# Delta rule: the first group's steps run on into the second group, v is turned back by VectorE, and HGRN's second gates come sooner

**Profiler page.** One profiled execution on the slowest core, in us unless ns is written; L12 is line 12 of the kernel. 1 busy time (PEld: TensorE's weight loads), 2 busy tenths in 40 slices (PEclk: granted clock), 3 DMA queues, 4 the chain that ended last, 5 costly groups with the idle time before them and its releaser, 6 DMA issues.

```text
span 2793.3 us, 38799 instructions
## 1 busy us (share of the span) xinstructions
PE 2750.5 (98%) x12767; PEld 2289.0 (82%) x12767; DVE 1252.4 (45%) x2621; ACT 1379.1 (49%) x1843; POOL 2339.7 (84%) x1831
## 2 busy tenths in 40 slices
PE   9999999999999899999999999999999999999998
PEld 7888888888888788888888887878878888888886
DVE  5232234224662555756746465545353323233234
ACT  4444444444444565655755545555445444444444
POOL 8988898888888676877867787878789999999997
PEclk9999999999999999999999999999999999999999
DMA  8555555555565444545445455544645555555553
GB/s 286 194 186 184 185 193 192 181 185 175 172 228 184 144 147 155 170 156 173 152 158 166 151 179 184 181 166 151 198 160 195 186 197 190 194 196 190 197 188 131
DMA packets 284353, 502.66 MB, mean 180 GB/s; under 512 B 18021, under 2 KB 68662, under 8 KB 283190
## 3 DMA queue, kind: packets, MB, share of 16 engines
q1 hardware_dynamic: 275606, 482.55, 52.6%
q10 hardware_dynamic: 8608, 18.24, 1.8%
HBM read 498.61 MB, written 2.12 MB: 179 GB/s over the span
## 4 chain that ended last, share of the span: by engine, by line
POOL 54%; PE 24%; issue 21%; POOLq 1%; DVE 0%; DVEq 0%; ACT 0%
POOL wlo L440 54%; PE acc L496 8%; PE acc L498 8%; PE acc L497 8%; POOLq L438 0%; POOLq L435 0%; DVE x_sb L2417 0%; POOLq L440 0%; DVE big L2393 0%; DVE kv L1865 0%; DVEq L165 0%; ACT small L1470 0%; DVE small L2384 0%; POOL eps_sb L434 0%; DVE small L2410 0%
## 5 line engine op out<-in xcount | busy, mean ns | idle before, releaser
L440 POOL TENSOR_TENSOR wlo<-raw,whi 128x512 fp32r<-128x512 f32 x1824 | 2339.2, 1316 | 436.5 <-ACT whi L1072 421.4
L1072 ACT ACTIVATE whi<-raw 128x1024 fp32r<-128x1024 f32 x910 | 958.4, 1060 | 1043.5 <-PE acc L498 998.1
L496 PE MATMUL acc<-whi,a_lo 128*128 128x512 f32 x2528 | 1000.4, 396 | 3.3 <-POOL wlo L440 2.4
L498 PE MATMUL acc<-whi,a_hi 128*128 128x512 f32 x2528 | 985.9, 390 | 0.0
L497 PE MATMUL acc<-wlo,a_hi 128*128 128x512 f32 x2528 | 985.4, 390 | 0.0
L496 PEld LDWEIGHTS acc<-whi,a_lo 128*128 128x128 f32 x2528 | 475.8, 188 | 103.7 <-POOL wlo L440 4.6
L498 PEld LDWEIGHTS acc<-whi,a_hi 128*128 128x128 f32 x2528 | 475.3, 188 | 99.9
L497 PEld LDWEIGHTS acc<-wlo,a_hi 128*128 128x128 f32 x2528 | 475.8, 188 | 97.1 <-issue 1.4
L496 PE MATMUL acc<-whi,b_lo 128*128 128x512 f32 x928 | 365.7, 394 | 0.0
L498 PE MATMUL acc<-whi,b_hi 128*128 128x512 f32 x928 | 361.4, 389 | 0.0
L497 PE MATMUL acc<-wlo,b_hi 128*128 128x512 f32 x928 | 361.2, 389 | 0.0
(11 more groups left out here) (307 smaller groups left out, 1969.0 us busy)
## 6 DMA issues: line engine op xcount, KB each, us to landing
raw<-in_w_in_ret SPq DMA_DIRECT2D x176, 512.0 KB, 4.4
raw<-in_w_in_gdn SPq DMA_DIRECT2D x176, 512.0 KB, 4.4
raw<-in_w_out SPq DMA_DIRECT2D x160, 512.0 KB, 4.5
raw<-in_w_mlp_in SPq DMA_DIRECT2D x128, 512.0 KB, 4.4
raw<-in_w_mlp_out SPq DMA_DIRECT2D x128, 512.0 KB, 4.5
raw<-in_w_in SPq DMA_DIRECT2D x80, 512.0 KB, 4.5
raw<-in_w_mem_kv SPq DMA_DIRECT2D x63, 512.0 KB, 4.8
cb<-log_decays ACTq DMA_DIRECT2D x6, 512.0 KB, 3.9
```

The lines of the kernel that those rows point to most:

```text
L440: part = pool.tensor_tensor(wlo[q % 4][:, c], raw_half[:, c], whi[q % 4][:, c].bitcast(f32), ALU.subtract)
L496: pe.matmul(dst, l, w_h, start=start and block == 0, stop=False)
L498: mm = pe.matmul(dst, h, w_h, start=False, stop=stop and block == KB - 1)
L1072: act.activation(whi[q % 4][:, :], raw[j][:, (q % 2) * HALF:(q % 2 + 1) * HALF], ACT.Copy).then_inc(hi_ready, 1)
```

**Old kernel.**

| what | value |
| --- | --- |
| time, median of 3 | 2792.7 us |
| the profiled execution: its own time | 2795.12 us |
| its span in the profile | 2793.3 us |
| TensorE matmuls busy | 2750.5 us (98%) |
| GpSimd busy | 2339.7 us (84%) |
| ScalarE busy | 1379.1 us (49%) |
| VectorE busy | 1252.4 us (45%) |
| mean granted TensorE clock | 0.996 of full speed |

**Reference program.**

```python
def gdn_branch(x, w_in, conv_w, a_log, dt_bias, norm_g):
    h = x @ w_in                                     # q, k, v, mq, z, a, b
    qkv = causal_conv_silu(h[..., :CONV_CH], conv_w) # 12 q/k heads, 24 v heads of 128
    ...
    o = gated_delta_rule(q, k, v, g, beta)           # triangular solves in chunks
    o = o * lax.rsqrt(jnp.mean(jnp.square(o), -1, keepdims=True) + NORM_EPS) * norm_g
    return o, mq, z

def hgrn2_mixer(q, f_pre, i, g, lb, norm_w):
    sig = jax.nn.sigmoid(f_pre)
    f = lbh + (1.0 - lbh) * sig
    k = (1.0 - lbh) * (1.0 - sig)
    o = hgrn2_chunk_scan(q, k, i, jnp.log(f))
    ...
```

**Change tried.** The first group's steps no longer stand two to a sub-block. They stand one to a sub-block in its unit of z and run on through the second group's units (`begun`, `first_places`); from the second group on everything else stands as before. VectorE's stream is put in another order for the second group to suit. The four transposes by TensorE that turn each tile of v back after its convolution (`gdn_v_back`, 8 for a group) are dropped, and VectorE makes them in 32 x 32 squares (`turn_v`) between the levels' steps. The product with the state for q (`qs`) moves one step later, and several fills change banks. In HGRN the second group's gates (ScalarE) and its second turn (TensorE) move by one or two sub-blocks.

```diff
     ("gdn", GROUPS, [
-        ["q", "kk", "rep"] + [f"p{s}" for s in LEVELS[3:]] + ["vn0", "qs"],
-        ["k", "kn", "ss", "va"] + [f"n{s}" for s in LEVELS[3:]] + ["o0", "o1"],
-        ["qk", "va2", "st", "vn1", "ba"],
-        ["vb", "vb2", "ks", "bb"],
+        ["q", "kk", "rep"] + [f"p{s}" for s in LEVELS[3:]] + ["vn0"],
+        ["k", "kn", "ss", "va"] + [f"n{s}" for s in LEVELS[3:]],
+        ["qk", "va2", "st", "ks", "vn1", "ba"],
+        ["vb", "vb2", "o0", "qs", "o1", "bb"],
     ]),
...
                 turn_natural("gdn", ("va", "vb"), g, n1)
-            def gdn_v_back(g, t):
-                pe.wait_ge(s["silu_done"], 3 * g + 3)
-                dst, done = take("gdn", ("va2", "vb2")[t], g)
-                for k in range(4):
-                    tr = pe.transpose(dst[:, k * P:(k + 1) * P], sq[:, k * SEQ + t * P:k * SEQ + (t + 1) * P], ident)
-                tr.then_inc(done, 1)
             def per_head(step, g, lhs, rhs):
...
                 mm.then_inc(done, 1)
+            def from_state(step, off, g):
+                dst, done = take("gdn", step, g)
+                for h in range(2):
+                    at = off + h * SEQ + P
+                    mm = pe.matmul(dst[:, h * SEQ:(h + 1) * SEQ], cv[:, at:at + P], st[:, h * SEQ:(h + 1) * SEQ],
+                                   start=True, stop=True)
+                mm.then_inc(done, 1)
             def gdn_run(g, n):
...
                     in_place("gdn", "n64", g)
+                    in_place("gdn", "va2", g)
+                    in_place("gdn", "vb2", g)
                     per_head("vn0", g, lambda hh: head(0, xi, hh), n1[:, 0:COL])
...
                     in_place("gdn", "st", g)
-                    for step, off in (("ks", COL), ("qs", 0)):
-                        dst, done = take("gdn", step, g)
-                        for h in range(2):
-                            at = off + h * SEQ + P
-                            mm = pe.matmul(dst[:, h * SEQ:(h + 1) * SEQ], cv[:, at:at + P], st[:, h * SEQ:(h + 1) * SEQ],
-                                           start=True, stop=True)
-                        mm.then_inc(done, 1)
+                    from_state("ks", COL, g)
                 if n == 3:
+                    from_state("qs", 0, g)
                     in_place("gdn", "ks", g)
...
                     mm.then_inc(done, 1)
-            def layer(m, w, b0, steps, phase, att, first_steps, placing, count, last_steps=None):
+            def layer(m, w, b0, steps, phase, att, first_steps, placing, count, last_steps=None, spread_first=False):
+                def begun(g, q):
+                    if spread_first and isinstance(g, int) and g == 0:
+                        at = q - 24
+                        steps(0, 17 + at if at < 14 else 19 + at)
+                    else:
+                        steps(g, q)
                 def body(g, pair, first=False):
...
                         if not first:
-                            steps(g - 1, 40 + q)
+                            begun(g - 1, 40 + q)
                         steps(g, 8 + q)
                     def in_z(q):
-                        steps(g - 1, 48 + q)
+                        begun(g - 1, 48 + q)
                         steps(g, 16 + q)
                     def in_first_z(q):
-                        steps(g, 16 + 2 * q)
-                        steps(g, 17 + 2 * q)
+                        if spread_first:
+                            begun(g, 24 + q)
+                        else:
+                            steps(g, 16 + 2 * q)
+                            steps(g, 17 + 2 * q)
                     if first:
...
                     else:
-                        wide(at, pair, wq - 1, 4 * b - 1, lambda q: steps(g - 1, 32 + q))
+                        wide(at, pair, wq - 1, 4 * b - 1, lambda q: begun(g - 1, 32 + q))
                         wide(at + 1, 1 - pair, wq, 4 * b, in_v)
...
                     gdn_level_n(g, 3 + (q - 24) // 2)
-                if q in (24, 26):
-                    gdn_v_back(g, (q - 24) // 2)
                 if q in range(33, 38):
...
                     gdn_sums()
-            layer(U_GDN, W_GDN, B_L1, gdn_steps, "gdn", "att1", gate_steps, "x1", 3)
+            layer(U_GDN, W_GDN, B_L1, gdn_steps, "gdn", "att1", gate_steps, "x1", 3, spread_first=True)
             def hgrn_steps(g, q):
-                if q in (-1, 3):
-                    hgrn_turn(g, (q + 1) // 4)
+                if q == -1:
+                    hgrn_turn(g, 0)
+                if q == 3 + g:
+                    hgrn_turn(g, 1)
                 if q == 6:
...
                 root(n, 226, small[:, 218:226], 8, 1.0 / P)
-            def layer(m, w, b0, steps, phase, att, first_steps=None, after=None, last_steps=lambda q: None):
+            def layer(m, w, b0, steps, phase, att, first_steps=None, after=None, last_steps=lambda q: None,
+                      spread_first=False):
+                def first_places(at):
+                    if at < 4:
+                        return (16 + at,)
+                    if at < 16:
+                        return (17 + at,)
+                    if at < 22:
+                        return (19 + at,)
+                    return {22: (41, 42), 23: ()}.get(at, (24 + at,))
                 def body(g, pair, first=False):
...
                     before = m if isinstance(g, int) and g == 1 else at - 4
+                    def begun(q):
+                        if spread_first and isinstance(g, int) and g == 1:
+                            for n in first_places(q - 24):
+                                steps(0, n, before, 1 - pair)
+                        else:
+                            steps(g - 1, q, before, 1 - pair)
                     def in_qk(q):
...
                             z_out(phase, 0, m + 2, 0)
-                        steps(g - 1, 32 + q, before, 1 - pair)
+                        begun(32 + q)
                         steps(g, q, at, pair)
                     def in_v(q):
-                        if not first:
-                            steps(g - 1, 40 + q, before, 1 - pair)
+                        if not first and q != 5:
+                            begun(40 + q)
                         steps(g, 8 + q, at, pair)
+                        if not first and q == 5:
+                            begun(40 + q)
                     def in_z(q):
-                        steps(g - 1, 48 + q, before, 1 - pair)
+                        begun(48 + q)
                         steps(g, 16 + q, at, pair)
...
                             half(at + 2, q)
-                            steps(g, 16 + 2 * q, at, pair)
-                            steps(g, 17 + 2 * q, at, pair)
+                            if spread_first:
+                                for n in first_places(q):
+                                    steps(0, n, at, pair)
+                            else:
+                                steps(g, 16 + 2 * q, at, pair)
+                                steps(g, 17 + 2 * q, at, pair)
                     else:
...
                     act.dma_start(cb[:, 0:1024].rearrange("p (t h c) -> p t h c", t=TT, h=4), src).then_inc(s["rows_here"], 16)
-                if n == (11 if is_first(g) else 4):
+                if n == (11 if is_first(g) else 8 if isinstance(g, int) and g == 1 else 4):
                     if not is_first(g):
...
                     act.activation(sq[:, :], sq[:, :], ACT.Silu).then_inc(s["silu_done"], 1)
-                if n in (27, 29):
-                    t = (n - 27) // 2
+                if n in (31, 32):
+                    t = n - 31
                     act.wait_ge(s["values_scaled"], g + 1)
...
                 act.activation(gates[:, 4 * n48:5 * n48], n1[:, 288:336], ACT.Exp).then_inc(s["gate_step"], 1)
-            layer(U_GDN, W_GDN, B_L1, gdn_steps, "gdn", "att1", gate_steps)
+            layer(U_GDN, W_GDN, B_L1, gdn_steps, "gdn", "att1", gate_steps, spread_first=True)
             act.wait_ge(s["branch_ready"], 2 * BR)
...
                     wide_out(u + 1, 1, ACT.Copy, tiles(n1), 0)
-                if q == 3 + 2 * g:
+                if q == 3 + g:
                     for n, step in enumerate(("fa", "fb")):
...
                         act.activation(b[:, :], b[:, :], ACT.Sigmoid).then_inc(s["forget_ready"], 1)
-                if q == 5 + 2 * g:
+                if q == 5 + g:
                     for n, step in enumerate(("ga", "gb")):
...
                         turn_rows(dst, src, i, (3,), slice(2, 4)).then_inc(filled[b], 1)
+            def turn_v(g, i):
+                (a, na), (b, nb) = fill("gdn", "va2", g), fill("gdn", "vb2", g)
+                if i == 0:
+                    dve.wait_ge(s["silu_done"], 3 * g + 3)
+                    dve.wait_ge(emptied[a], na - 1)
+                    dve.wait_ge(emptied[b], nb - 1)
+                def square(j, tiles):
```

(57 more changed lines are left out.)

**Effect.** The kernel needs nearly the same time, 0.30% less.

The changed kernel takes 2785.65 us (median of 8 runs, 2781.18 to 2788.41) against 2793.15 us before (2790.93 to 2795.43): 7.5 us less, ratio 0.9970, 95% interval 0.9961 to 0.9978. So it is faster, by less than half of the 17 us that were forecast. The profiled executions, 2782.82 and 2795.12 us on their own, are 12.3 us apart, as their spans are (2781.0 and 2793.3 us).

A forecast was written before the change was run, and what follows sets the result against it. The prediction took TensorE to bound the kernel. Savings of 24.6 us less about 7.6 us of added costs gave 17 us gained, so 2776 us, with a range of 2769 to 2787.

The forecast's parts named there:

- 12.1 + 2 less 4 to 6: Spread of the first group's steps: 12.1 us idle and 2 us clock gained, 4 to 6 us back as a new wait.
- What bounds the kernel: Steady stretch of the delta rule: TensorE bounds, busy 99.80 of 100 us, so TensorE work removed is time removed.
- The first group's 12.1 us: First group's unit of z: TensorE idles 12.1 us; one step to a sub-block should remove nearly all of it.
- The new wait in the second group: Second group: VectorE's convolution and output turn run late, so 4 to 6 us come back as TensorE's wait.
- the delayed convolution: Second group on VectorE: the convolution starts 8 to 10 us later relative to the unit.
- VectorE's wait for o1: Second group: VectorE waits for TensorE's o1 between its turn of q and k and its convolution; no separate size.
- The 7.6 us that I took off the gain: Whole kernel: about 7.6 us of added costs, subtracted from 24.6 us of savings.
- 1 to 2 for v: VectorE's squares of v, about 7 us a group in its waits between levels: 1 to 2 us leak out as cost.
- The 2 us for the clock: First group's unit of z: granted clock 0.86 after the longest wait; full clock estimated to gain 2 us more.
- The 7.2 us for the transposes of v: TensorE's 48 transposes of v: cost 7.2 us in all, none overlapped by a wait, saved by dropping them.
- The 3.3 us for HGRN: HGRN's second group: TensorE stands once for VectorE, 3.3 us, which the earlier gates should cover.

**Why the prediction was right or wrong.**

**The main cause.** Spreading the first group's steps over single sub-blocks, the largest part of the change, brought nothing by the medians: with it undone alone the kernel took 2785.92 us, with it 2785.65. It filled the 12.1 us that TensorE had stood idle in the first group, and VectorE then came late in the second group. Much of that lateness is neither work nor a missing operand: VectorE's small operations waited for GpSimd's running one. In the changed kernel copies of 4 columns took up to 1.27 us where they took 0.16 before, because the new order puts them into a stretch in which GpSimd subtracts without a gap, and the nine operations that make the second group's factors took 6.1 us and not 1.4. With only those rearranged so that none copies within SBUF or reads two operands from there, they took 1.4 us again beside the same dense subtractions, TensorE's wait of 2.9 us for the second group's 8 x 8 squares was gone, and the kernel took 2777.67 us, 8.0 us less. In that kernel the spread was worth about 8 us (2777.67 against 2785.92 without it; each beside its own runs of the kernel before, 15.5 and 8.0 us less), the lower end of what I had put on it (12.1 + 2 less 4 to 6). How the 8.0 us split is less certain than their cause: between the profiled executions about 4 us follow from the rearrangement, and the rest lies in the scatter of the changed kernel's runs.

By the Trainium skill, page "SBUF — State Buffer", section "Who interferes with whom", a VectorE copy in a two-port mode, or a VectorE operation with two SBUF inputs beside a GpSimd instruction that reads SBUF, needs a port pair that it shares with GpSimd, and whichever starts second is blocked for the other's whole instruction. The traces agree: 1.09 to 1.34 us for operations that otherwise take 0.15 to 0.17, beside subtractions of 1.3 us, and 0.15 to 0.18 again with at most one operand in SBUF.

**What bounds the kernel: right.** TensorE is at 99.80 of 100 us in a steady stretch before and at 99.77 after, and work or waits taken from it shortened the kernel where no other engine was late next.

**The first group's 12.1 us: right in place, lost again.** The two windows of that stretch, 17.71 and 20.17 of 25 us busy before, are at 25.00 and 24.77 in the changed kernel.

**The new wait in the second group, forecast as 4 to 6 us: the step that failed.** I summed VectorE's added work at the durations of the kernel before, and took those as fixed. TensorE's waits there came to 8.1 us in the changed kernel's profile (3.0, 2.9, 1.3, 0.9) and to 11.1 with the spread alone, where the nine operations took 8.5 us. The place, the delayed convolution (10.2 us later against the start of VectorE's turn of q and k, forecast as 8 to 10) and VectorE's wait for o1, the first group's last output product (7.1 us), were as forecast. The lateness at the squares is shown to come from the held-up operations; for the wait of 3.0 us at the state step, ahead of which six small copies took 3.5 us and not 0.5, that is likely and was not tested. The 7.6 us that I took off the gain were not worked out either: my own terms, 4 to 6 for this wait and 1 to 2 for v, add up to 5 to 8.

**The 2 us for the clock: wrong in sign.** I let the lower clock go with the old waits and put none behind the new one. The granted clock fell to 0.86 of full speed in 25 us after the longest wait before, which is 3.5 us lost (0.14 of 25), and to 0.86 and 0.93 in two such stretches after the change, 5.2 us lost. The forecast gain of 2 us was a loss of about 1.7. With 12 extra matmuls that filled the two waits the clock stayed at 1.00 in both stretches, and the third group still began only 0.3 us sooner; but each set of six took 5.3 us or more, longer than the waits, and TensorE came 2.1 us late behind it, so what the clock alone costs here stays open, at an estimate of 2.4 to 4.5 us (0.3, and up to 2.1 more for each overrun).

**The 7.2 us for the transposes of v: mis-sized.** With v turned by VectorE alone the kernel was 1.3 us faster (ratio 0.9992, interval 0.9983 to 1.0001, so zero is not excluded). The busy time books the tail of each burst, which overlaps the next matmul: starts show 0.44 us for four and not 0.60, or 5.3 us in all. From the third to the sixth group the change saved 1.8 us, 0.6 a group, against 0.9 by that reckoning. The remainder I can't place; the 1 to 2 us of leakage that I took off are inside it.

**The 3.3 us for HGRN: right, and too small.** The wait is gone and the moved steps were worth about 6.7 us by the medians, 5.6 by the ratios: 3.3 us of wait were followed by 1.7 us lost at half clock, which I had not counted. Between 0.6 and 1.7 us stay unexplained, near the scatter of the medians. By the Trainium skill, page "TensorE: Matmul & The Clock Gate", section "HAM oscillation — how this bites in real kernels", a wait can drop TensorE to half clock and the work behind it then starts slow; the trace agrees, with 0.67 granted in the 5 us behind this wait.

**The sum.** In medians, HGRN's 6.7, v's 1.3 and nothing for the spread make 8.0, against 7.5 measured. The terms that I had put down, at the middle of their ranges, were 3.3 for HGRN, 5.7 for v and 9.1 for the spread with its clock: two were too large and one too small, so a part of the miss was hidden. The changed kernel scattered over 7.2 us from run to run, the kernel with the factors' operations rearranged over 2.7. The mean granted clock goes with the changed kernel's scatter (0.994 or 0.995 in its four runs from 2787.18 to 2788.41 us, 0.996 to 0.998 in the four from 2781.18 to 2784.13), and behind the same wait of 3.0 us one profile shows 0.86 in 25 us and another 0.93, so how long TensorE stays at the lower clock is part of the scatter. What decides that was not shown.

**What to carry to other kernels.**

When a change moves an engine's instructions in time, its small operations do not keep their durations: look at what the engine beside it does in the new stretch, and if chains of tiny VectorE operations lie on the path, keep them from copying within SBUF or reading two operands there, or place them where GpSimd rests. A removed instruction is worth the difference of start to start, not its busy time, and a removed wait is worth the wait and the half clock behind it, unless another engine is late next. Before filling a wait with matmuls to test the clock, check how long one of them lasts from start to start, as a set that outlasts the wait hides the answer. A wait in an early stage that is filled can come back one stage later: follow the chain of the slow engine through to the next place where the bound engine meets it.

**What the hardware showed that was not expected.**

Copies of 4 columns on VectorE took 1.17 to 1.34 us beside back-to-back GpSimd subtractions and 0.16 us otherwise, eight times as long; reciprocals and operations with one operand in PSUM kept 0.13 to 0.20 us beside the same subtractions. It is not each operation that waits: two with two SBUF operands took 0.15 us in the same stretch, right behind one that had waited. GpSimd is busy 77% of the time in the steady groups, and yet in five of the six groups of the changed kernel the copy at the head of this chain took 0.16 us, because the nine operations fell into a gap of GpSimd of 1.5 to 2.4 us. In the second group, where the new order had closed that gap, it took 1.27 us.
